# Bonus sums as 2-column products at the end of the period, and no read-key products between the last merges

### What is the reference?

```python
for d in range(N_DIR):
    w_log = -jax.nn.softplus(-(w0[d] + jnp.tanh(xw @ w1[d]) @ w2[d])) - 0.5
    decay = jnp.exp(-jnp.exp(heads(w_log)))
    a = heads(jax.nn.sigmoid(a0[d] + (xa @ a1[d]) @ a2[d]))
    k_d = k_h * (1 + (a - 1) * k_a_h)
    ...
    yl, _ = wkv_scan(decay[:, Lc:], k_d[:, Lc:], v_h[:, Lc:], kk[:, Lc:], a[:, Lc:], rl, s_ctx, rev)
    b_d = jnp.sum(r_h * k_d[:, lo:] * r_k_f, axis=-1, keepdims=True) * v_h[:, lo:]
    y = y_d if y is None else y + y_d
    bonus = b_d if bonus is None else bonus + b_d
```

### Which lines change?

The bonus sum of a chunk becomes eight products in which the 128x128 tile of `r * k_d` is the weight and `rksel`, two columns for each tile, moves, so that it gives 128 tokens by 16 heads. TensorE does them after the next state, at the end of periods 2 to 5, into bank 1. VectorE adds them to `bonus` directly, just ahead of its part of the next elimination; the two transposes of period 6 go. The first key pairs of the next period wait for that addition. ScalarE's sigmoids, which write over the tile, wait for the bonus product as before, at its new place. In period 7 the first read-key pairs (`q2_mm`) move from between the two steps of the 32-merge to behind them. The output products wait for both halves of U at once. The DMA transfers of the diagonals of the factor tiles are as they were.

```diff
@@ -122,6 +122,7 @@
         omka = rw(KT)
+        rksel = rw(KT, 2)
         bonus = rw(NT, HEADS)
@@ -178,8 +179,6 @@
         S.append(ck(KT, HS))
-        rk_rows = ck(KT, HEADS)
-        bonus_T = ck(NT, P)[0:HEADS, :, :]
         Z = route.rearrange("p (k i) -> p k i", i=NB)
@@ -585,6 +584,7 @@
                                     pattern=[[-2, KT], [-1, 2], [0, HS]], channel_multiplier=1))
+            make(pool.memset(rksel, 0.0))
             CONSTS.append(made[0])
@@ -719,7 +719,7 @@
                 d = ITEMS[n][0]
-                act.wait_ge(z_mm, 2 * n + 2 if n in (5, 6) else 2 * n + g + 1)
+                act.wait_ge(z_mm, 2 * n + g + 1)
                 if n:
@@ -1026,7 +1026,10 @@
                 link(dve.transpose(Z0, bc(pairs_of, 2, [P, 16, HEADS, 2])))
-                dve.tensor_scalar(omka, ka_cols, -1.0, 1.0, ALU.mult, ALU.add).then_inc(kk_ready, 1)
+                link(dve.tensor_scalar(omka, ka_cols, -1.0, 1.0, ALU.mult, ALU.add))
+                for h in range(2):
+                    link(dve.tensor_copy(rksel[64 * h:64 * h + 64, :, h], rk_cols[64 * h:64 * h + 64, :]))
+                dve.memset(bonus, 0.0).then_inc(kk_ready, 1)
                 dve.wait_ge(kk_ready, 1)
@@ -1084,7 +1087,7 @@
                 dve.wait_ge(s_mm, LAST0)
-                dve.wait_ge(bon_ev, NI - LAT0 + 1)
+                dve.wait_ge(bon_ev, NI - LAT0)
                 dve.wait_ge(wo_in, 64)
@@ -1171,17 +1174,6 @@
 
-            def add_bonus(n, b):
-
-                t = ITEMS[n][1] - 2
-                new = bank(b)[0:HEADS, 0:P]
-                dve.wait_ge(bon_mm, n - LAT0 + 1)
-                if n - LAT0 < 2:
-                    dve.tensor_copy(bonus_T[:, t, :], new).then_inc(bon_ev, 1)
-                else:
-                    dve.tensor_tensor(bonus_T[:, t, :], bonus_T[:, t, :], new, ALU.add).then_inc(bon_ev, 1)
-                dve.wait_ge(bon_ev, n - LAT0 + 1)
-
             sums(0)
@@ -1193,11 +1185,6 @@
             dve.memset(F, 0.0).then_inc(dve_made, 1)
-            dve.wait_ge(pj_mm, 27)
-            link(dve.memset(rk_rows, 0.0))
-            for h in range(2):
-                own = rk_rows.rearrange("p m c -> p (m c)")[64 * h:64 * h + 64, h:h + 18 * 7 + 1:18]
-                dve.tensor_copy(own, rk_cols[64 * h:64 * h + 64, :]).then_inc(dve_made, 1)
             dve.wait_ge(cst, CONSTS[2])
@@ -1217,11 +1204,6 @@
                     y_norm(1, 4)
-                if n + 2 < NI and lat(n + 2):
-                    add_bonus(n + 2, 4)
-                elif n == LAST0:
-                    dve.wait_ge(bon_mm, NI - LAT0 + 1)
-                    dve.tensor_copy(bonus.rearrange("p t h -> p (t h)"), bank(4)[:, 0:NT * HEADS]).then_inc(bon_ev, 1)
                 if lat(n):
@@ -1238,6 +1220,11 @@
 
+                if n + 2 < NI and lat(n + 2):
+                    t = ITEMS[n + 2][1] - 2
+                    dve.wait_ge(bon_mm, n + 2 - LAT0 + 1)
+                    dve.tensor_tensor(bonus[:, t, :], bonus[:, t, :], bank(1)[:, 0:16], ALU.add).then_inc(bon_ev, 1)
+                    dve.wait_ge(bon_ev, n + 2 - LAT0 + 1)
                 if n + 1 < NI:
@@ -1654,22 +1641,14 @@
 
-            def bonus_sum(n, b, m):
-                return pe.matmul(bank(b)[0:HEADS, 0:P], rk_rows[:, m, :], sig[:, m, :], start=(m == 0), stop=(m == KT - 1))
-
-            def low_rank(n, g, b, bonus_of=None):
+            def low_rank(n, g, b):
 
...
                 for m in range(4 * g, 4 * g + 4):
-                    if bonus_of is not None:
-                        for j in range(2 * (m % 4), 2 * (m % 4) + 2):
-                            bonus_mm = bonus_sum(bonus_of, 4, j)
                     for i, src, rows, to in ((1, loa, slice(64 * d, 64 * d + 64), b),
...
                                        src[rows, P * c:P * c + P], start=True, stop=True)
-                if bonus_of is not None:
-                    bonus_mm.then_inc(bon_mm, 1)
                 mm.then_inc(z_mm, 1)
@@ -1713,15 +1692,11 @@
 
-            def from_state(at, left, d, bonus_of=None):
+            def from_state(at, left, d):
 
                 for h in range(HEADS):
-                    if bonus_of is not None and h % 2 == 0:
-                        bonus_mm = bonus_sum(bonus_of, 4, h // 2)
                     mm = pe.matmul(own(at, h), left[rows_of(h), h // 2, :], S[d][rows_of(h), h // 2, :],
                                    start=False, stop=True, skip_group_check=True)
-                if bonus_of is not None:
-                    bonus_mm.then_inc(bon_mm, 1)
                 return mm
@@ -1795,6 +1770,8 @@
                     pe.wait_ge(s_out, n)
+                if 1 <= n and n + 1 < NI and lat(n + 1):
+                    pe.wait_ge(bon_ev, n + 1 - LAT0 + 1)
                 pairs(KTn, ATn, 0, 0, q1_mm)
@@ -1812,9 +1789,6 @@
                     turned(BTn)
-                elif n == NI - 1:
-                    pe.wait_ge(q1_ev, 2 * n + 1)
-                    pairs(KTn, RTn, 0, 0, q2_mm)
 
@@ -1826,9 +1800,8 @@
                 if lat(n):
-                    if n < NI - 1:
-                        pe.wait_ge(q1_ev, 2 * n + 1)
-                        pairs(KTn, RTn, 0, 0, q2_mm)
+                    pe.wait_ge(q1_ev, 2 * n + 1)
+                    pairs(KTn, RTn, 0, 0, q2_mm)
                     pe.wait_ge(q1_ev, 2 * n + 2)
@@ -1859,35 +1832,19 @@
                     values(3072, buf2, c)
-                    if n + 2 < NI:
-                        pe.wait_ge(bk_tok, 2 * n + 2)
-                        pe.wait_ge(prod_r, n + 2 - LAT0 + 1)
-                    elif n == LAST0:
-                        pe.wait_ge(nr_ev, 2 * (n + 1) + 2)
-                        pe.wait_ge(bon_ev, NI - LAT0)
-                        for t in range(NT):
-                            mm = pe.transpose(bank(4)[:, HEADS * t:HEADS * t + HEADS], bonus_T[:, t, :], ident[0:HEADS, 0:HEADS])
-                        mm.then_inc(bon_mm, 1)
-                    from_state(3072, RTn, d, n + 2 if n + 2 < NI else None)
+                    from_state(3072, RTn, d)
                     pe.wait_ge(m4_ev, n + 1)
...
                     if n < LAST0:
-                        pe.wait_ge(bon_ev, n + 2 - LAT0 + 1)
+                        pe.wait_ge(bk_tok, 2 * n + 2)
                     elif n + 1 < NI:
-                        pe.wait_ge(bon_ev, NI - LAT0 + 1)
+                        pe.wait_ge(nr_ev, 2 * (n + 1) + 2)
                     pairs(BTn, RTn, 4, 1, q3_mm)
...
                     pe.wait_ge(bk_tok, 2 * n + 2)
-                    if lat(n + 2):
-                        pe.wait_ge(prod_r, n + 2 - LAT0 + 1)
-                        pe.wait_ge(dve_made, 6)
-                        low_rank(n + 3, 1, 6, n + 2)
-                        pe.wait_ge(bon_ev, n + 2 - LAT0 + 1)
-                        low_rank(n + 3, 0, 4)
-                    else:
-                        low_rank(n + 3, 0, 4)
-                        low_rank(n + 3, 1, 6)
+                    low_rank(n + 3, 0, 4)
+                    low_rank(n + 3, 1, 6)
 
@@ -1896,6 +1853,12 @@
                     mm.then_inc(u_mm, 1)
+
+                def bonus_sums():
+                    pe.wait_ge(prod_r, n + 2 - LAT0 + 1)
+                    for m in range(8):
+                        mm = pe.matmul(bank(1)[:, 2 * m:2 * m + 2], sig[:, m, :], rksel[:, m, :], start=True, stop=True)
+                    mm.then_inc(bon_mm, 1)
 
@@ -1911,6 +1874,9 @@
                     next_state()
+                if n + 2 < NI and lat(n + 2):
+                    pe.wait_ge(u_ev, 2 * n + 2)
+                    bonus_sums()
                 if lat(n):
@@ -1925,9 +1891,8 @@
                         turned_y(1, 0)
+                    pe.wait_ge(u_ev, 2 * n + 2)
                     for h in range(HEADS):
-                        if h % 8 == 0:
-                            pe.wait_ge(u_ev, 2 * n + h // 8 + 1)
                         mm = pe.matmul(own(3072, h), buf1[:, place(h), :], U[:, 64 * h:64 * h + 64], start=False, stop=True, skip_group_check=True)
```

### What did one profiled run look like?

How to read it: one execution, slowest core, us unless ns; L and a number is a source line. 1 busy time by engine, 2 the same in 40 slices (tenths; PEclk the granted TensorE clock), 3 DMA queues, 4 the chain that set the end, 5 groups by cost and what they waited for, 6 DMA issues and landing times.

```text
span 1376.2 us, 24094 instructions
## 1 busy us (share of the span) xinstructions
PE 1305.3 (95%) x10498; PEld 849.8 (62%) x10498; DVE 439.5 (32%) x880; ACT 319.2 (23%) x594; POOL 180.3 (13%) x402
## 2 busy tenths in 40 slices
PE   6899999998989999999999999999999999999996
PEld 4455445887879989974445444487448874445443
DVE  1600454566686647550000001110153060001003
ACT  4211134385554422131000000221020031000001
POOL 1000006756264650000000000000000000000000
PEclk9999999996899999999999999999998999999999
DMA  9984011000000050856999999994489715999991
GB/s 329 317 297 178 1 61 63 13 15 14 14 14 10 6 180 15 337 214 233 425 426 429 428 428 406 397 382 137 142 294 418 307 62 217 425 427 427 428 428 59
DMA packets 92234, 323.48 MB, mean 235 GB/s; under 512 B 32304, under 2 KB 33632, under 8 KB 78576
## 3 DMA queue, kind: packets, MB, share of 16 engines
q1 hardware_dynamic: 91648, 321.93, 59.9%
q0 software_dynamic: 64, 0.07, 0.1%
q10 hardware_dynamic: 432, 0.14, 0.0%
HBM read 317.94 MB, written 1.05 MB: 232 GB/s over the span
## 4 chain that ended last, share of the span: by engine, by line
PE 84%; DVE 7%; POOL 3%; DMA 2%; ACT 2%; issue 2%; ACTq 0%; DVEq 0%; POOLq 0%
PE psum L2054 17%; PE psum L1498 9%; PE psum L2072 9%; PE psum L2028 5%; PE psum L2037 4%; PE psum L1609 4%; PE psum L2169 4%; PE psum L2132 4%; PE psum L1639 3%; PE psum L1712 3%; PE psum L1518 3%; PE psum L1680 2%; PE psum L1721 2%; POOL arena L338 1%; DMA arena<-in_w_mod 1%
## 5 line engine op out<-in xcount | busy, mean ns | idle before, releaser
L2054 PE MATMUL psum<-arena 128*64 128x512 f32 x1088 | 237.2, 594 | 3.4 <-ACT arena L873 3.4
L2054 PEld LDWEIGHTS psum<-arena 128*64 128x64 f32 x1088 | 78.8, 137 | 152.6 <-issue 149.4
L1498 PE MATMUL psum<-arena 128*128 128x128 f32 (+2 forms) x560 | 130.3, 393 | 1.5 <-DVE arena L1035 1.5
L2072 PE MATMUL psum<-arena 128*64 128x512 f32 x544 | 122.2, 602 | 2.3 <-ACT arena L877 2.3
L1498 PEld LDWEIGHTS psum<-arena 128*128 128x128 f32 x560 | 86.2, 191 | 42.4 <-issue 36.8
L1424 DVE TENSOR_TENSOR arena<-arena,psum 128x512 f32<-128x512 f32 x17 | 18.4, 1081 | 288.0 <-PE psum L2054 288.0
L335 POOL TENSOR_TENSOR arena<-arena 128x58 f32<-128x58 f32 (+16 forms) x181 | 80.9, 447 | 75.4 <-DVE arena L1152 61.9
L2072 PEld LDWEIGHTS psum<-arena 128*64 128x64 f32 x544 | 39.1, 138 | 75.7 <-issue 75.7
L338 POOL TENSOR_TENSOR arena<-arena 128x58 f32<-128x58 f32 (+16 forms) x181 | 83.2, 459 | 14.2
L2037 PE MATMUL psum<-arena 128*128 (+1 forms) x272 | 67.9, 386 | 4.0 <-DVE arena L1426 4.0
L2028 PEld LDWEIGHTS psum<-arena 128*128 128x128 f32 x544 | 62.0, 192 | 12.9 <-issue 12.2
(11 more groups left out here) (302 smaller groups left out, 1652.8 us busy)
## 6 DMA issues: line engine op xcount, KB each, us to landing
arena<-in_ex_w_gate SPq DMA_DIRECT2D x34, 2048.0 KB, 12.8
arena<-in_ex_w_up SPq DMA_DIRECT2D x34, 2048.0 KB, 15.2
arena<-in_ex_w_down SPq DMA_DIRECT2D x34, 2048.0 KB, 15.2
arena<-in_w_mod SPq DMA_DIRECT2D x24, 2048.0 KB, 12.4
arena<-in_sg_w_in SPq DMA_DIRECT2D x8, 2048.0 KB, 19.8
arena<-in_sg_w_out SPq DMA_DIRECT2D x4, 2048.0 KB, 21.2
arena<-in_rw_wk SPq DMA_DIRECT2D x2, 2048.0 KB, 21.1
arena<-in_rw_wv SPq DMA_DIRECT2D x2, 2048.0 KB, 7.9
```

What stands on the lines that cost most here:

```text
L1498: mm = pe.matmul(dest, lhs(i), rhs(i), start=(i == 0), stop=(i == k - 1))
L2054: mm = pe.matmul(bank(4 + j)[SLOTS * e:SLOTS * e + SLOTS, :], xs[:, k, SLOTS * e:SLOTS * e + SLOTS], w[2 * j + e][:, FFN * k:FFN * k + FFN ...
L2072: mm = pe.matmul(bank(6 + hf)[SLOTS * e:SLOTS * e + SLOTS, :], heT[:, k, SLOTS * e:SLOTS * e + SLOTS], w[4 + e][:, D * k + 512 * hf:D * k ...
```

### How fast was the old version?

| what | before |
|---|---|
| median of 3 runs | 1377.5 us (1374.04 to 1387.65) |
| the profiled execution | 1377.98 us, span 1376.2 us |
| TensorE busy | 1305.3 us, 95% of the span |
| VectorE busy | 439.5 us, 32% |
| ScalarE busy | 319.2 us, 23% |
| GpSimd busy | 180.3 us, 13% |
| granted TensorE clock, mean | 0.974 |
| share of TensorE in the chain that ended last | 84% |

### What was predicted before the run?

It took TensorE, nearly always busy in the scan's eight periods, to bound the kernel. Terms of -3.2 + 0.3 + 0.3 - 0.5 = -3.1 us gave 1374.5 us, range 1369 to 1382.

### What happened to the run time?

New time over old: 1.0077, so slower.

The changed kernel is a little slower: 1390.32 us median (all 20 runs) against 1377.53 us (all 20 runs). The ratio is 1.0077, 95% interval [1.005, 1.0104]. A second measurement gave 1.0079 [1.0033, 1.0126].

A forecast was written before the change was run, and what follows sets the result against it.

The forecast's parts named there:

- The old bonus products: TensorE, periods 4 and 5: state products take 5.4 us with the bonus between, 2.00 us alone, so 3.4 us off each.
- The new bonus sum: TensorE at the period's end: 16 records take 1.9 us, estimated from the U products' 32 records in 3.79 us.
- The sum of the work: Whole kernel: -3.2 + 0.3 + 0.3 - 0.5 = -3.1 us.
- Periods 2 and 3 would give nothing: Periods 2 and 3: TensorE time saved becomes a gap before the first merge, with 0.3 us counted as lost.
- the wider gap before the first merge of the next period: TensorE between periods: waits as VectorE's elimination now waits for the bonus at the period's end; 0.3 us lost.
- elimination near 359.3: VectorE, period 2: the new bonus sum should end near 359.3, against the elimination's earlier start at 359.2.
- The way to slower that it named: Before period 3: wider gap brings a second lower-clock stretch, about 12 us, so 1387 us; slower by over 1% got 0.07.
- within 1%: Whole kernel: chance 0.88 of a time within 1%, against 0.05 for faster and 0.07 for slower by over 1%.
- In period 7 moving the first read-key pairs behind the second merge step: TensorE, period 7: putting the read-key pairs behind the second merge step saves some 0.5 us.
- the output products' wait for both halves of U: Period 6: output products wait for both halves, costing 0.6 us, while two transposes and a wait leave, 0.3 us.

### Why was the prediction wrong?

The main cause of the loss is the clock of TensorE, and what sets it off is one wait. VectorE adds the bonus ahead of its part of the next elimination, the work that readies the next chunk's triangular system, and the product it adds now comes at the very end of the period, the stretch of the loop that handles one chunk. So the elimination starts only after TensorE's work of the period, and TensorE, which has less to do, idles before the first merge of period 3, its first product that needs the eliminated blocks: 2.26 us in place of 0.58 us. Then, in the profiled run, the granted clock goes from 1.00 to the lower level (0.52 over 28 us) while TensorE is busy throughout. Over whole runs, by medians, the changed kernel spent 105.7 us at the lower level against 71.7 us, which costs half of the difference, 17.0 us. The work saved is 4.9 us. When only the start of that elimination and of the next was held back by 2.05 us in the kernel before, with nothing else of the change, the ratio was 1.0105 [1.0069, 1.014], the time at the lower level rose by 24.4 us and the same 28 us stretch at 0.51 appeared. With the new products and their addition back at the old places the loss was gone (ratio 0.9998 [0.9958, 1.0037]), and 17.4 of the 34.0 us at the lower level with it.

The forecast was 1374.5 us, within 1369 to 1382; measured were 1390.3 us. Point by point:

- The old bonus products, inside the products with the state, cost 3.4 us in each of periods 4 and 5, it said. Right: the state products of period 4 take 1.84 us to the next start (435.03 to 436.87) where it had been 5.4 us, so 3.6 us went.
- The new bonus sum would take 1.9 us. Right: 1.95 us for its 16 records at the full clock.
- The sum of the work, 3.1 us saved. The sign was right and the size a little small: 4.9 us at the full clock. (Its own 3.4 less 1.9 is 1.5 us per period, but 1.6 went into the sum.)
- Periods 2 and 3 would give nothing, and the wider gap before the first merge of the next period would cost 0.3 us. This is the step that failed. It priced idle time of TensorE at its own length, where holding back the elimination alone brought 24.4 us more at the lower level, worth 12.2 us, and the whole change 34.0 us, worth 17.0 us. The place and the moment of the gap were foreseen (elimination near 359.3, measured 359.66), its price was not: a stretch at half the clock behind it.
- The way to slower that it named was this one: a second low stretch behind the wider gap, about 12 us, 1387 us. It rested on one earlier stretch in the same trace (6.98 of 10 us busy, clock 0.62). The row was read rightly, but the warning went into neither the sum nor the range, which ended at 1382 us. The chances hid this: 1387 us is 0.7% slower, so it fell under "within 1%" with 0.88, and so does the measured 0.8%.
- In period 7 moving the first read-key pairs behind the second merge step would save 0.5 us, and the output products' wait for both halves of U would cost 0.6 us: 0.1 us together. This missed too, by little. In the changed kernel's trace TensorE waits 0.77 us before the output products and 0.78 us before the second merge step. From the start of the U products of period 6 to the start of the second step of the 64-merge in period 7 it took 22.69 us before and 23.65 us in the kernel with the bonus products back at the old places, at the full clock in both; with the two small parts undone it took 22.46 us. So they cost about 1 us.

The Trainium skill, on its page "TensorE: Matmul & The Clock Gate", Part 1, section "What's actually happening", says that "the default state is throttled, and activity releases the throttle." The trace agrees on the direction: 4.50 us busy of 8 us and then 0.52, 6.43 us busy of 8 us and then 1.00. Another trace doesn't: with the bonus products back at the old places the clock fell at 424 us to 0.56, after 16 us in which TensorE was busy throughout, and there the measurement decides.

Three things stay open. A gap of the same length doesn't always cost the same: in the changed kernel a gap of 2.26 us was followed by 28 us at 0.52 and the next one, 2.25 us, by some 7 us at the lower level; with the old amount of products put back, 2.24 us was followed by 28 us at 1.00. The new products at the old places still left 88.3 us at the lower level, against 71.7 us before, which ate their gain; less work of TensorE may be part of that, but putting the old amount back in the changed kernel left 112.2 us. And with the gap before the first merge of period 3 filled alone the four runs were slower (1.0164), with a first stretch of over 50 us in the profile that starts ahead of the edit. They may be no more than the longest runs of the changed kernel. With all three gaps filled, before the first merges of periods 2, 3 and 4, the time at the lower level fell to 53.3 us.

### What carries over to other kernels?

Where the clock of an engine can fall behind a gap, the gap isn't priced by its length: here about 2 us of extra idle time between periods went with a loss of 11 to 14 us of the run (ratios 1.0079 and 1.0105). So before moving work of the busiest engine, see what the other engines wait for in order. Here an addition of 0.17 us, put ahead of 7 us of elimination on VectorE, held all of it until the end of the period. And split every ratio into time at the full clock and time at the lower level before judging a change, since here the two had opposite signs.

### What did the runs show of the hardware?

- A stretch at the lower level lasts long though TensorE is busy throughout: 28.00 us busy of 28.00 us at 0.52 behind the merge of period 3, and 50.95 us of 52.00 us at 0.50 where only the gap before the first merge of period 3 was filled.
- The clock can fall while TensorE is busy throughout: busy 4.00 us of every 4 us from 408 to 424, then 0.55 from 424 to 447, with the new bonus products at the old places.
- Products without use can pay: 26 of them (identity by 256 columns) added at three gaps cost 5.7 us at the full clock and made the changed kernel 0.7% faster than the kernel before (ratio 0.9932 [0.9892, 0.9973]).
- Two columns were no cheaper than 64: with a 128x128 weight tile for each product, 16 records of 2 columns took 1.95 us (0.12 us each) and 32 records of 64 columns 3.79 us (0.12 us each). What sets this pace no run parts.
